# Gating branch of the second mixer: eight weight slots as seven half-size products inside the scan

## The chip, the cores and the metric

The program runs on one core of a Trainium2 chip. Its time is the device time of one execution in microseconds (us); the figure quoted for a kernel is the median of its runs. All data are 32-bit floats. The engines are named as the profile names them: PE is TensorE, DVE is VectorE, ACT is ScalarE, POOL is GpSimd, SP is SyncE, which here issues the DMAs. PE writes its products into PSUM, eight banks of 512 columns; POOL has no part in PSUM here and works on SBUF alone.

## What is computed

The reference is a chain of three transformer-like blocks on 512 tokens of width 1024. The change touches the mixer of the second block, which has two branches that read the same normalized input `x`:

```
za = x @ w_in[:, 2048:4096]            # gating branch, both halves of 1024 columns
z = gelu(za); u, v = split(z, 2)
v = group-wise layer norm of v (8 groups of 128 channels, per token)
sv = einsum('gts,bnsgd->bntgd', ws, v) + b_s
y_gmlp = u * sv

xbc = silu(causal_conv(x @ w_in[:, 6144:9216]));  xs, B, C = split(xbc)
y_ssm = chunked state-space scan of xs (32 heads of 64 channels) + skip * xs
y_ssm = groupnorm(y_ssm * silu(x @ w_in[:, 4096:6144]))
mixed = sigmoid(gate_a) * (y_gmlp @ w_proj_a) + sigmoid(gate_b) * (y_ssm @ w_proj_b);   h = h + mixed @ w_out
```

`u` is wanted with channels on the partitions, `v` with tokens on the partitions.

## The kernel before

**Weights.** A ring `weight_ring` has four slots of 1 MB. Every product of the program takes its slots in one fixed order (`WeightStream`, `Product`). `send` (L118) lets SP issue the DMA of a slot once the semaphore `used` says that the slot four places ahead of it in the order is finished; `wait_full` makes an engine wait for the landing. In the second mixer the order is dt, bc (4 slots), xs (8), gmlp_u (4), gmlp_v (4), ssm_z (8), gate_a2 and so on.

**Two forms of a product.** The plain form (`tile_pe`, L2308) takes two tiles of 128 output channels from a slot; each tile is 8 matmuls of 512 columns (L2330), and for gmlp_v 16 matmuls of 256 columns (L2321). The seven-product form (`Sevens`, L925) splits the 1024x256 weights and the 512 tokens into halves and computes seven half-size products instead of eight: 28 matmuls of 256 columns for a slot, its *job* (`JOB = 28`). In exchange POOL forms sums of quarter blocks of the weights ahead of the job (`sums_pool`, L972, four additions), in double buffers, so the sums of slot n wait until slot n-2 is used; ACT copies one half bank out of PSUM (`one_act`), and DVE makes four additions out of PSUM (`three_dve` L1041, `five_dve` L1047, `all_dve` L1055). The right-hand side needs sums of the token halves too (`Halves`: `first_sums`, and `last_sum` L919, which overwrites part of the normalized input and so must come after the last plain tile that reads it).

**The scan.** `SecondMixer.tensor` (L2372) runs 16 pairs of heads. In pair j PE does `turn_pe` (four transposes), `states_pe` (three matmuls, waits for DVE's `factors_dve` of the pair) and `outputs_pe` (waits for `weighted`, `aged`, `stated`). Behind each of the three PE does a stretch of side work, products that the scan doesn't need. The side work is counted in units of one 256-column matmul (a 512-column matmul is two units), and

```python
def share(self, slot):                      # slot 0..47, three to a pair
    total = (len(self.tiles) - self.first["xs"] - 2) * TILE + JOB
    return -(-(slot + 1) * total // (3 * SSM_PAIRS))
```

says how many units are to be done by the end of stretch `slot`. Before, the side work is 14 tiles of xs, 8 of gmlp_u, 8 of gmlp_v (16 units each) and job 0 of ssm_z: 508 units.

The other engines run the same pairs, in program order, one pair ahead where they prepare:
- SP: `spread_line(j)` (L2277) loads the decay line of pair j (buffers `ab`) once `outputs_pe` of pair j-2 is done; it stands in one queue with the slots' DMAs, one slot and one line by turns.
- POOL: `relative_pool(j)` (L2588, eight operations of 128 columns, line 2597) when that line has landed, then `weight_pool(j)` (L2601, line 2607) when ACT's exponentials of pair j are there. At j = 13 the sums of the first ssm_z slot stand behind `weight_pool(13)`, so ahead of `relative_pool(14)`.
- ACT: `decays_act(j+1)` (L2713, two exponentials) in stretch 3j+1, after the table load; activations of side tiles in between.
- DVE: in stretch 3j `factors_dve(j)` (L2940, line 2949), in 3j+1 `state_dve(j)`, in 3j+2 `aged_dve(j+1)` (L2968, line 2972), then the side work that ended in this stretch, then the skip addition `summed` of pair j (line 2818). The convolution of an xs tile is four DVE operations.

Of the kernel before, what the change touches and what calls it, by code (L numbers as in the profile page):

```python
# [924 lines left out]
class Sevens:  # L925


    H = T // 2
# [3 lines left out]
    def __init__(self, K, plans, banks, sums_at, parts_at, made=None):  # L932
        self.K, self.banks, self.sums_at, self.parts_at, self.made = K, banks, sums_at, parts_at, made
        self.slots = [(plan, k) for plan in plans for k in range(plan.slots)]
# [5 lines left out]
        self.read_all = take(self.results)  # L940

# [25 lines left out]
    def passed(self, n):  # L967

        plan, k = self.slots[n]
        return self.K.stream.used, plan.first + k + 1  # L970

    def sums_pool(self, pool, n, before_last=lambda: None):  # L972
        K, own = self.K, self.K.own_pool.of(pool)
        plan, k = self.slots[n]
        at, pairs = plan.slot_of(k) * SLOT, plan.kt // 2
# [13 lines left out]

    def left(self, plan, k, n, m, p):  # L990
        if m in (3, 5, 6):
            at = self.weight_sum(n, {5: 0, 6: 1, 3: 2}[m]) + p * P
            return self.K.work[:, at:at + P]
        i, kt = {1: (0, 0), 2: (0, 1), 4: (1, 1), 7: (1, 0)}[m]
        return plan.slot(k % WEIGHT_SLOTS)[:, 2 * p + kt, i * P:(i + 1) * P]

    def job_pe(self, pe, j, source, ready, by_pair=False):
# [3 lines left out]
        plan, c = self.jobs[j]  # L1001
        for part in range(plan.ksplit):
# [18 lines left out]
    def bank_free_pe(self, pe, j, m):  # L1021
        if m == 1:
# [8 lines left out]
    def done(self, j):  # L1031
        plan, c = self.jobs[j]
        return plan.done(c)

    def one_act(self, act, j):
        if j:
            act.wait_ge(*self.read_three(j))
        act.wait_ge(*self.one(j + 1))
# [1132 lines left out]
class SecondMixer:  # L2171
# [3 lines left out]
    ORDER = (("bc", 8), ("xs", 16), ("gmlp_u", 8), ("gmlp_v", 8))  # L2175
# [3 lines left out]
    def __init__(self, K, d, tables, X, U, plans, sums, norm):  # L2179
# [7 lines left out]
        self.dense = Sevens(K, [plans[name] for name in self.DENSE], (1, 2, 0, 7), self.weight_sums_at, [self.u_sums + 6 * T + i * HALF_BANK for i in range(4)], self.made)  # L2187
# [13 lines left out]
    def places(self):  # L2201
# [14 lines left out]
        self.weight_sums_at = (self.bt, self.bt + T, self.bt + 2 * T), (self.mask, self.acum_n, self.w_rows)  # L2216
        self.gain, self.bias, self.token_bias = (self.bt + 3 * T + i * GMLP_GROUPS * P for i in range(3))
# [6 lines left out]
    def take_signals(self):  # L2224
# [4 lines left out]
            ab0=16 * 8, ab1=16 * 8, first=20, read0=14, read1=13, read2=13, ready=24, grouped=4, copied=4, masked=4,  # L2229
# [3 lines left out]
            u_summed=2, a_summed=1, b_summed=4, out_summed=4).items()}  # L2233
# [74 lines left out]
    def tile_pe(self, pe, place):  # L2308
# [47 lines left out]
    def share(self, slot):  # L2356

        total = (len(self.tiles) - self.first["xs"] - 2) * TILE + JOB
        return -(-(slot + 1) * total // (3 * SSM_PAIRS))

    def slot_ends(self):
# [60 lines left out]
    def side_ready_pe(self, pe, name, m, p):  # L2422

        S = self.s
        if name == "ssm_z":
            if m in (1, 2, 5) and p == 0:
                bank = {1: 1, 2: 2, 5: 0}[m]
                pe.wait_ge(*self.was_read(max(place for place in range(len(self.tiles)) if place % 3 == bank)))
            if m in (6, 7) and p == 0:
                pe.wait_ge(*S["u_summed"](1 if m == 6 else 2))  # L2430
        elif name == "w_proj_a":
# [113 lines left out]
    def gpsimd(self, pool):  # L2545
# [65 lines left out]
    def scalar(self, act):  # L2611
# [21 lines left out]
        ends = self.slot_ends()  # L2633
        for slot in range(3 * SSM_PAIRS):
            j = slot // 3
            for place in ends.get(slot, []):
                if self.tiles[place][0] == "xs":
                    self.silu_act(act, place)
                else:
                    self.gelu_act(act, place)  # L2640
# [61 lines left out]
    def gelu_act(self, act, place):  # L2702
        A = self.A
        name, c = self.tiles[place]
        act.wait_ge(*self.done(place))
        if name == "gmlp_u":
            last = act.activation(A(self.gu + c * T, T), self.bank_of(place), ACT.Gelu_apprx_tanh)
        else:
            last = act.activation(A.strided(self.gv + 2 * (c % 2) * D + (c // 2) * 256, (D, 2), (1, 256)), by(self.bank_of(place), 256),
                                  ACT.Gelu_apprx_tanh)  # L2710
        last.then_inc(*self.read(place))
# [67 lines left out]
    def vector(self, dve):  # L2779
# [23 lines left out]
        ends = self.slot_ends()  # L2803
# [1832 lines left out]
```

## Time and profile before

| what | value |
|---|---|
| runs | 3657.5, 3659.45, 3660.45 us; median 3659.45 us |
| the profiled execution | 3656.66 us, of which the span of its instructions is 3654.9 us |
| PE busy | 3603.6 us, 99% of the span |
| mean granted TensorE clock | 0.997 of full speed |
| the scan (first `turn_pe` to the end of ssm_z job 0) | 1691.34 to 1962.04 us of the span |
| DVE, ACT, POOL busy over the span | 43%, 21%, 39% |

PE is the engine that sets the time nearly everywhere, so the table has to be read by PE's waits: what keeps it from its next matmul. The trace has two records for each matmul of this kernel, so "x22" in a row of the timeline is 11 matmuls of the program, that is 11 units at 256 columns.

### The profile page before, as it was taken

How to read it: one execution, taken by the hardware profiler on the slowest of the kernel's cores; microseconds unless marked ns; L12 is line 12 of the kernel's file. 1: busy time of each engine (PE TensorE's matmuls, PEld its weight loads, DVE VectorE, ACT ScalarE, POOL GpSimd, SP SyncE). 2: the span in 40 equal slices, each digit the busy share in tenths (PEclk: the TensorE clock that was granted, in tenths of full speed). 3: DMA queues.
4: the chain of work that ended last, by engine and by line, in shares of the span. 5: the costliest groups of instructions: out<-in, count | busy, mean ns of one | idle time of the engine just before them, and what ended most of it. 6: DMA issues, size and time to landing. Idle time of an engine off the chain costs nothing.

```text
span 3654.9 us, 45277 instructions
## 1 busy us (share of the span) xinstructions
PE 3603.6 (99%) x18809; PEld 2853.6 (78%) x18809; DVE 1564.1 (43%) x2392; ACT 779.2 (21%) x1403; POOL 1415.3 (39%) x1199
## 2 busy tenths in 40 slices
PE   8999999999999999999999999999999999999999
PEld 7888768675888888864568888888887467758888
DVE  3221210422446422135636633588622464358851
ACT  2000152222221100012334310100012454330000
POOL 4554200000645355414546665366640111016653
PEclk9999999999999999999999999999999999999999
DMA  4322445422342333231233222232223400023222
GB/s 134 89 84 84 82 65 73 67 47 65 63 80 82 83 90 89 86 97 61 92 99 104 81 82 92 81 92 83 85 87 102 92 24 5 6 69 93 84 84 75
DMA packets 370383, 286.27 MB, mean 78 GB/s; under 512 B 11283, under 2 KB 360083, under 8 KB 370180
## 3 DMA queue, kind: packets, MB, share of 16 engines
q1 hardware_dynamic: 369892, 283.11, 29.5%
q8 instruction: 149, 2.44, 0.3%
q14 instruction: 54, 0.44, 0.0%
q10 hardware_dynamic: 288, 0.27, 0.0%
HBM read 280.64 MB, written 2.72 MB: 78 GB/s over the span
## 4 chain that ended last, share of the span: by engine, by line
PE 95%; DVE 2%; ACT 1%; DMA 1%; issue 1%; SPq 0%; DVEq 0%; ACTq 0%
PE psum L618 43%; PE psum L1013 17%; PE psum L2330 5%; PE psum L3328 3%; PE psum L1609 2%; PE psum L1644 2%; PE psum L1398 2%; PE psum L4166 2%; PE psum L2321 2%; PE psum L1394 2%; PE psum L1430 2%; PE psum L3901 1%; PE psum L587 1%; PE psum L3412 1%; PE psum L3432 1%; PE psum L1630 1%
## 5 line engine op out<-in xcount | busy, mean ns | idle before, releaser
L618 PE MATMUL psum<-work 128*128 128x256 f32 (+1 forms) x2400 | 551.5, 381 | 0.3 <-DVE work L751 0.3
L537 POOL TENSOR_TENSOR work<-weight_ring 128x512 f32<-128x512 f32 x132 | 163.0, 1235 | 909.3 <-PE psum L618 731.5
L618 PEld LDWEIGHTS psum<-work 128*128 128x128 f32 x2400 | 455.9, 190 | 66.6 <-DVE work L751 0.7
L618 PE MATMUL psum<-work,weight_ring 128*128 128x256 f32 (+1 forms) x2080 | 481.8, 381 | 0.0
L618 PE MATMUL psum<-normalized,weight_ring 128*128 128x256 f32 (+1 forms) x2016 | 466.7, 381 | 3.2 <-DVE normalized L738 3.2
L618 PEld LDWEIGHTS psum<-work,weight_ring 128*128 128x128 f32 x2080 | 395.2, 190 | 57.2
L618 PEld LDWEIGHTS psum<-normalized,weight_ring 128*128 128x128 f32 x2016 | 382.8, 190 | 61.0 <-DVE normalized L738 4.5
L762 DVE TENSOR_TENSOR work<-work,psum 128x512 f32<-128x512 f32 (+1 forms) x100 | 68.6, 686 | 640.8 <-PE psum L618 640.8
L696 ACT ACTIVATE work<-psum 128x256 f32<-128x256 f32 (+1 forms) x100 | 38.6, 386 | 1093.7 <-PE psum L618 1093.7
L1013 PE MATMUL psum<-work,weight_ring 128*128 128x256 f32 x1088 | 252.8, 379 | 0.0
L1013 PE MATMUL psum<-work 128*128 128x256 f32 x1056 | 246.9, 379 | 0.0
L1013 PEld LDWEIGHTS psum<-work,weight_ring 128*128 128x128 f32 x1088 | 206.5, 190 | 28.0
L2330 PE MATMUL psum<-normalized,weight_ring 128*128 128x512 f32 x512 | 227.2, 595 | 0.0
L799 DVE SCALAR_TENSOR_TENSOR work<-work,vector_columns 128x510 f32<-128x510 f32 (+1 forms) x176 | 223.8, 1329 | 0.0
L1013 PEld LDWEIGHTS psum<-work 128*128 128x128 f32 x1056 | 200.6, 190 | 29.0 <-issue 1.9
L1261 POOL TENSOR_TENSOR work<-work 128x512 f32<-128x512 f32 x8 | 10.1, 1267 | 467.7 <-PE psum L1533 271.4
L542 POOL TENSOR_TENSOR work<-weight_ring,work 128x512 f32<-128x512 f32 x132 | 185.5, 1405 | 0.0
L2330 PEld LDWEIGHTS psum<-normalized,weight_ring 128*128 128x128 f32 x512 | 94.4, 190 | 107.5 <-issue 106.4
L540 POOL TENSOR_TENSOR weight_ring<-weight_ring 128x512 f32<-128x512 f32 x132 | 174.7, 1323 | 0.0
L539 POOL TENSOR_TENSOR work<-work,weight_ring 128x512 f32<-128x512 f32 x132 | 168.5, 1277 | 10.4
L982 POOL TENSOR_TENSOR work<-weight_ring 128x512 f32<-128x512 f32 x52 | 66.8, 1284 | 255.8 <-PE psum L1013 243.0
L618 PE MATMUL psum<-normalized,work 128*128 128x256 f32 (+1 forms) x672 | 159.9, 381 | 0.0
(542 smaller groups left out, 5464.1 us busy)
## 6 DMA issues: line engine op xcount, KB each, us to landing
weight_ring<-in_w_in SPq DMA_DIRECT2D x73, 1024.0 KB, 7.7
weight_ring<-in_w_ffn_in SPq DMA_DIRECT2D x88, 512.0 KB, 5.2
weight_ring<-in_ffn_w_up SPq DMA_DIRECT2D x44, 512.0 KB, 4.8
weight_ring<-in_ffn_up SPq DMA_DIRECT2D x44, 512.0 KB, 5.1
weight_ring<-in_w_ffn_out SPq DMA_DIRECT2D x16, 1024.0 KB, 5.1
weight_ring<-in_w_out SPq DMA_DIRECT2D x12, 1024.0 KB, 5.1
work<-decay_sums SPq DMA_DIRECT2D x16, 512.0 KB, 4.3
weight_ring<-in_w_proj_b SPq DMA_DIRECT2D x8, 1024.0 KB, 5.3
```

Of the source, the lines that this page charges most:

```text
L537: own(pool.tensor_tensor(s1, a21, a22, ALU.add))
L539: own(pool.tensor_tensor(s2, s1, a11, ALU.subtract))
L540: pool.tensor_tensor(a21, a11, a21, ALU.subtract)
L542: pool.tensor_tensor(s4, a12, s2, ALU.subtract).then_inc(self.weight_sums.h, 1)
L618: last = pe.matmul(K.ps[:, self.BANK[m] * T:self.BANK[m] * T + self.H], left(m, p), right(pe, m, p), start=first and p == 0, stop=last_par ...
L799: last = dve.scalar_tensor_tensor(out=acc[ct][:, n:T], in0=raw[ct][:, 0:T - n], scalar=weight[ct][n], in1=acc[ct][:, n:T], op0=ALU.mult, o ...
L1013: last = pe.matmul(self.half_bank(m), self.left(plan, k, n, m, p), source.right(m, part * pairs + p), start=first and p == 0 and m in (1, ...
L1394: last = pe.matmul(K.bank(b), w, U[:, kt * TM:kt * TM + T], start=kt == 0, stop=kt == KD - 1)
L1398: last = pe.matmul(K.bank(b + h, HALF), w, U[:, at:at + HALF], start=kt == 0, stop=kt == KD - 1)
L1430: pe.matmul(K.bank(first + t // 2, 256, P, (t % 2) * 256), U[:, kt * TM + t * P:kt * TM + (t + 1) * P], plan.slot(k)[:, kt, 0:256], start= ...
L2330: last = pe.matmul(self.bank_of(place), plan.slot(k)[:, kt, ct * P:(ct + 1) * P], src[:, kt * stride:kt * stride + T], start=kt == 0, stop ...
L3328: last = pe.matmul(K.bank(4 + n % 3), plan.slot(k)[:, kt, ct * P:(ct + 1) * P], self.U[:, kt * TM:kt * TM + T], start=kt == 0, stop=kt == ...
```

## The change

gmlp_u and gmlp_v leave the list of plain tiles and become eight jobs of the seven-product form, run as side work in the scan ahead of ssm_z's job 0. For gmlp_v the roles of the operands are exchanged so that tokens come out on the partitions (`token_job_pe`): two jobs share a pair of slots, and both slots are reported as used at the end of the second. POOL gets the weight sums of the four gmlp_u slots (behind `weight_pool` of pairs 6 to 9), of the two pairs of gmlp_v slots (behind pairs 10 and 12, operations of 1024 columns instead of 512), and `last_sum` moves from behind the scan to pair 7. The dense jobs behind the scan keep their form; their banks are renumbered from (1, 2, 0, 7) to (0, 1, 2, 7).

```diff
-    ORDER = (("bc", 8), ("xs", 16), ("gmlp_u", 8), ("gmlp_v", 8))
+    ORDER = (("bc", 8), ("xs", 16))
...
+        banks, parts = (0, 1, 2, 7), [self.u_sums + 6 * T + i * HALF_BANK for i in range(4)]
+        self.gmlp = Sevens(K, [plans["gmlp_u"], plans["gmlp_v"]], banks, self.gmlp_sums_at, parts, by_token=[plans["gmlp_v"]])
...
     def passed(self, n):
 
         plan, k = self.slots[n]
-        return self.K.stream.used, plan.first + k + 1
+        return self.K.stream.used, plan.first + (2 * k + 2 if plan in self.by_token else k + 1)
...
+    def token_sums_pool(self, pool, n):
...
+        for i in range(2):
+            plan.wait_full(pool, 2 * k + i)
+        pool.wait_ge(*self.passed(n - 2))
+        own(pool.tensor_tensor(s1, a21, a22, ALU.add))
+        own.wait()
+        own(pool.tensor_tensor(s2, s1, a11, ALU.subtract))
+        pool.tensor_tensor(s3, a11, a21, ALU.subtract)
+        own.wait()
+        pool.tensor_tensor(s4, a12, s2, ALU.subtract).then_inc(self.weight_sums.h, 1)
...
+            if p == pairs - 1 and m == 4:
+                last.then_inc(*((self.K.stream.used, 2) if t else (self.halfway.h, 1)))
...
     def side_pe(self, pe, start, stop):
         for place in range(start, stop):
             yield from self.tile_pe(pe, place)
+        for j in range(len(self.gmlp.jobs)):
+            for _ in self.gmlp.job_pe(pe, j, self.u_side, self.gmlp_ready_pe if j == 0 else lambda pe, m, p: None):
+                yield 1
         for _ in self.job_pe(pe, "ssm_z", 0):
             yield 1
...
-        total = (len(self.tiles) - self.first["xs"] - 2) * TILE + JOB
+        total = (len(self.tiles) - self.first["xs"] - 2) * TILE + (len(self.gmlp.jobs) + 1) * JOB
...
+    def job_ends(self, kinds):
+
+        first = (len(self.tiles) - self.first["xs"] - 2) * TILE
+        out = sorted((first + j * JOB + at, kind, j) for j in range(len(self.gmlp.jobs))
+                     for kind, at in dict(one=4, three=12, five=20, all=28, open=30).items() if kind in kinds)
+        return [(self.slot_of(unit), kind, j) for unit, kind, j in out]
...
+        G = self.gmlp
         for j in range(SSM_PAIRS):
             self.relative_pool(pool, j)
             self.weight_pool(pool, j)
+            if 6 <= j <= 9:
+                G.sums_pool(pool, j - 6)
+            if j == 7:
+                pool.wait_ge(*self.plans["xs"].done(7))
+                self.u_side.last_sum(pool, 0, KD // 2).then_inc(S["u_summed"].h, 1)
+            if j == 10:
+                pool.wait_ge(*S["out"](8))
+                G.sums_pool(pool, 4)
+            if j == 12:
+                pool.wait_ge(*S["out"](12))
+                G.sums_pool(pool, 5)
             if j == 13:
-                pool.wait_ge(*S["out"](12))
+                pool.wait_ge(*G.passed(4))
                 D.sums_pool(pool, 0)
-        pool.wait_ge(*self.plans["gmlp_v"].done(3))
-        self.u_side.last_sum(pool, 0, KD // 2).then_inc(S["u_summed"].h, 1)
...
+            for at, kind, job in jobs:
+                if at == slot:
+                    self.gmlp_dve(dve, kind, job)
```

**POOL, behind the operations of pair 7.** First the kernel before, from `relative_pool(8)` over `weight_pool(8)` to `relative_pool(9)`; stage_signal_27 and 28 are the landings of the decay lines, 46 is the end of `outputs_pe`, 43 ACT's exponentials.

```order
L2597 TENSOR_SCALAR work<-work 128x128 [waits stage_signal_46,stage_signal_27]
L2597 TENSOR_SCALAR work<-work 128x128 x7
L2607 TENSOR_TENSOR work<-work 128x1024 [waits stage_signal_43]
L2597 TENSOR_SCALAR work<-work 128x128 [waits stage_signal_46,stage_signal_28]
L2597 TENSOR_SCALAR work<-work 128x128 x7
```

The kernel after, from `last_sum` of pair 7 (L922) to `relative_pool(9)` (L2675; `weight_pool` is L2685 there, the four sums are L988 to L994).

```order
L922 TENSOR_TENSOR normalized<-normalized 128x4x256 [waits weight_slots_used]
L2675 TENSOR_SCALAR work<-work 128x128 [waits stage_signal_46,stage_signal_27]
L2675 TENSOR_SCALAR work<-work 128x128 x7
L2685 TENSOR_TENSOR work<-work 128x1024 [waits stage_signal_43]
L988 TENSOR_TENSOR work<-weight_ring 128x512 [waits weight_slots_used,weight_slot_full_0]
L990 TENSOR_TENSOR work<-work,weight_ring 128x512 [waits own_pool]
L991 TENSOR_TENSOR weight_ring<-weight_ring 128x4x128
L994 TENSOR_TENSOR work<-weight_ring,work 128x512 [waits own_pool]
L2675 TENSOR_SCALAR work<-work 128x128 [waits stage_signal_46,stage_signal_28]
L2675 TENSOR_SCALAR work<-work 128x128 x7
```

Between two pairs' operations there now stand operations that wait for `weight_slots_used`, a count that PE raises at the end of a slot's last job.

**PE, pairs 8 and 9.** Before, from `turn_pe(8)` (L2488) over `states_pe(8)` (L2497) to the first rows of `outputs_pe(8)` (L2511); one row is a run of like matmuls, counted once each.

```order
L2488 MATMUL psum<-identity,work 128x128 x4
L2330 MATMUL psum<-normalized,weight_ring 128x512 x6
L2497 MATMUL psum<-work 128x128 x3
L2330 MATMUL psum<-normalized,weight_ring 128x512 x5
L2511 MATMUL psum<-work 64x128 x4
L2515 MATMUL psum<-work 64x128 x2
```

After, from `turn_pe(8)` (L2556) over `states_pe(8)` (L2565) to `outputs_pe(8)` (L2579).

```order
L2556 MATMUL psum<-identity,work 128x128 x4
L1067 MATMUL psum<-work 128x256 x2
L1067 MATMUL psum<-normalized,weight_ring 128x256 x4
L1067 MATMUL psum<-normalized,work 128x256 x4
L2565 MATMUL psum<-work 128x128 x3
L1067 MATMUL psum<-work,weight_ring 128x256 x4
L1067 MATMUL psum<-normalized,weight_ring 128x256 x6
L2579 MATMUL psum<-work 64x128 x4
```

The four matmuls `psum<-work,weight_ring` behind `states_pe(8)` are the last product of gmlp_u's job 0: slot u0 is reported as used there, and not before `states_pe(8)`.

## Rows read from the trace of the kernel before

**Rows 1.** Page, part 1: busy us, share, instructions by engine.

```profile
PE 3603.6 (99%) x18809; PEld 2853.6 (78%) x18809; DVE 1564.1 (43%) x2392; ACT 779.2 (21%) x1403; POOL 1415.3 (39%) x1199
```

**Rows 2.** PE's waits, 1690 to 1965 us: in total, times, longest.

```profile
PE psum L2497 <- DVE work L2949: 3.4, 4, 1.3
```

**Rows 3.** Timeline of PE: start, length, line, operation, records, [idle before].

```profile
1862.63 5.32 PE L2330 MATMUL psum<-normalized,weight_ring 128*128 128x512 f32 x12
1867.79 0.83 PE L2497 MATMUL psum<-work 128*128 128x128 f32 x6
...
1912.08 0.60 PE L2488 MATMUL psum<-identity,work 128*128 128x128 f32 x4
1912.51 4.91 PE L2321 MATMUL psum<-weight_ring,normalized 128*128 128x256 f32 x22
1917.27 0.83 PE L2497 MATMUL psum<-work 128*128 128x128 f32 x6
1917.93 4.48 PE L2321 MATMUL psum<-weight_ring,normalized 128*128 128x256 f32 x20
1922.35 0.66 PE L2511 MATMUL psum<-work 128*64 128x128 f32 x8
...
1924.02 5.02 PE L2321 MATMUL psum<-weight_ring,normalized 128*128 128x256 f32 x22
1928.88 0.60 PE L2488 MATMUL psum<-identity,work 128*128 128x128 f32 x4
```

**Rows 4.** Timeline of POOL, late in the scan.

```profile
1895.52 5.54 POOL L2597 TENSOR_SCALAR work<-work 128x128 f32<-128x128 f32 x8 [2.12 <-DMA work<-decay_sums]
1907.84 2.36 POOL L2607 TENSOR_TENSOR work<-work 128x1024 f32<-128x1024 f32 x1 [6.78 <-ACT work L2717]
1915.23 1.26 POOL L982 TENSOR_TENSOR work<-weight_ring 128x512 f32<-128x512 f32 x1 [5.03 <-DMA weight_ring<-in_w_in]
...
1920.27 5.53 POOL L2597 TENSOR_SCALAR work<-work 128x128 f32<-128x128 f32 x8
1926.97 2.35 POOL L2607 TENSOR_TENSOR work<-work 128x1024 f32<-128x1024 f32 x1 [1.17 <-ACT work L2717]
1929.30 6.51 POOL L2597 TENSOR_SCALAR work<-work 128x128 f32<-128x128 f32 x8
...
1947.66 2.38 POOL L922 TENSOR_TENSOR normalized<-normalized 128x1024 f32<-128x1024 f32 x1 [3.87 <-PE psum L2321]
```

**Rows 5.** Timelines of ACT (first row) and DVE (the others).

```profile
1925.84 1.06 ACT L2717 ACTIVATE work<-work 128x1024 f32<-128x1024 f32 x1 [2.35 <-POOL work L2597]
...
1927.87 2.54 DVE L2972 TENSOR_TENSOR work<-work 128x1024 f32<-128x1024 f32 x1 [8.43 <-ACT work L2718]
1930.34 0.73 DVE L2818 SCALAR_TENSOR_TENSOR work<-work,psum 128x512 f32<-128x512 f32 x1
1930.99 1.27 DVE L2949 TENSOR_TENSOR work<-psum,work 128x512 f32<-128x512 f32 x2
...
1958.40 0.68 DVE L1044 TENSOR_TENSOR work<-work,psum 128x512 f32<-128x512 f32 x1
1959.12 0.69 DVE L1051 TENSOR_TENSOR work<-work,psum 128x512 f32<-128x512 f32 x1
1959.84 0.42 DVE L1053 TENSOR_TENSOR work<-work,psum 128x256 f32<-128x256 f32 x1
```

**Rows 6.** Timeline of SP's queue: when DMAs are issued.

```profile
1907.77 0.34 SPq L2283 DMA_DIRECT2D work<-decay_sums  x1
1908.15 0.43 SPq L126 DMA_DIRECT2D weight_ring<-in_w_in  x1
```

**Rows 7.** Third mixer: PE's timeline, then a window with the granted clock (0.50).

```profile
3198.17 1.53 PE L4195 MATMUL psum<-work 128*128 128x512 f32 x2 [2.07 <-DVE work L4358]
3202.11 2.04 PE L4195 MATMUL psum<-work 128*128 128x512 f32 x2 [2.41 <-DVE work L4358]
...
3199.00:3203.00 4.00, 1.59 (x2) 0.50 (x2) 2.25 (x4) 2.63 (x4) 0.00 (x0) 0.50 0.00 0
```

More of the change, by code:

```diff
@@ L940, in __init__ @@
         self.read_all = take(self.results)
+        self.halfway = take(sum(plan.slots // 2 for plan in by_token)) if by_token else None
     def job(self, plan, c=0):
@@ new lines, in token_left, with token_job_pe @@
+    def token_left(self, plan, k, n, m, p):
+        places = self.sums_at[n]
+        if m in (3, 5, 6, 7)[:len(places)]:
+            at = places[{5: 0, 6: 1, 3: 2, 7: 3}[m]][p // 2] + (p % 2) * 256
+            return self.K.work[:, at:at + 256]
+        i, kt = {1: (0, 0), 2: (0, 1), 4: (1, 1), 7: (1, 0)}[m]
+        return plan.slot((2 * k + i) % WEIGHT_SLOTS)[:, 2 * p + kt, 0:256]
+    def token_job_pe(self, pe, j, source, ready):
+        plan, c = self.jobs[j]
+        k, t = c // 2, c % 2
+        n, pairs = self.slot(plan, k), plan.kt // 2
+        for i in range(2):
+            plan.wait_full(pe, 2 * k + i)
+        for m, p in [(m, p) for m in self.ORDER for p in range(pairs)]:
+            if p == 0:
+                self.bank_free_pe(pe, j, m)
+                if m == 6:
+                    pe.wait_ge(*self.weight_sums(n + 1))
+            ready(pe, m, p)
+            last = pe.matmul(self.half_bank(m), source.right(m, p)[:, t * P:(t + 1) * P], self.token_left(plan, k, n, m, p),
+                             start=p == 0 and m in (1, 2, 5, 3), stop=p == pairs - 1, skip_group_check=True)
+            if p == pairs - 1 and m in (1, 6, 7):
+                last.then_inc({1: self.one, 6: self.three, 7: self.five}[m].h, 1)
+            if p == pairs - 1 and m == 4:
+                last.then_inc(*((self.K.stream.used, 2) if t else (self.halfway.h, 1)))
+            yield
@@ L2424, in side_ready_pe @@
         S = self.s
[L2425 to L2431, printed above, removed]
+        if name == "w_proj_a":
             if m == 1:
@@ L2636, in scalar @@
             for place in ends.get(slot, []):
[L2637 to L2640, printed above, removed]
+                self.silu_act(act, place)
+            for at, kind, job in jobs:
+                if at == slot and kind == "one":
+                    self.gmlp.one_act(act, job)
+                elif at == slot:
+                    self.gelu_act(act, job)
             if slot % 3 == 1 and j + 1 < SSM_PAIRS:
@@ L2700, in silu_act, with gmlp_at, gelu_act @@
         act.activation(at, at, ACT.Silu).then_inc(self.s["ready"].h, 1)
[L2702 to L2711, printed above, removed]
+    def gmlp_at(self, j):
+        H = HALF_BANK
+        if j < 4:
+            return [self.gu + j * 2 * T + i * H for i in range(4)]
+        at = self.gv + (j % 2) * D + (j - 4) // 2 * T
+        return [at + 2 * D * half + H * slot for slot in range(2) for half in range(2)]
+    def gelu_act(self, act, j):
+        A, S = self.A, self.s
+        act.wait_ge(*self.gmlp.read_all(j + 1))
+        at = self.gmlp_at(j)[0]
+        gate = A(at, 2 * T) if j < 4 else A.strided(at, (2 * D, 2), (1, T))
+        act.activation(gate, gate, ACT.Gelu_apprx_tanh).then_inc(S["u_open" if j < 4 else "v_open"].h, 1)
     def decays_act(self, act, j):
@@ L2802, in vector @@
         self.aged_dve(dve, 0)
-        ends = self.slot_ends()
+        ends, jobs = self.slot_ends(), self.job_ends(("three", "five", "all"))
         for slot in range(3 * SSM_PAIRS):
@@ L2812, in vector @@
             for place in ends.get(slot, []):
[L2813 to L2814 removed]
+                self.convolve_dve(dve, own, place)
+            for at, kind, job in jobs:
+                if at == slot:
+                    self.gmlp_dve(dve, kind, job)
             if slot % 3 == 2:
```

68 lines of the change are left out of this document (46 added, 22 removed).

## The prediction

> **What bounds the kernel now.** I read the busy shares first, then PE's waits, then the timelines of the scan. PE is busy 99% of the span [rows 1], so the first question is how many PE operations go away, and the second whether PE, which hardly waits now, will wait afterwards. In the scan all its waits for DVE are four short ones in front of `states_pe`, 3.4 us in total [rows 2], in the first pairs, where DVE convolves two xs tiles a pair. Late in the scan PE's rows follow each other without a gap [rows 3]; POOL, ACT and DVE show long idle times there, but they form one chain per pair that ends in PE's `states_pe`, and what counts is its slack.
>
> **PE's prices** [rows 3]. 22 records, 11 units, take 4.76 us (1912.51 to 1917.27): 0.432 us a unit. A 512-column matmul is worth two: six take 5.16 us (1862.63 to 1867.79). `turn_pe` takes 0.43, `states_pe` 0.66, `outputs_pe` 1.67, and the stretch behind each of the last two costs 0.1 more than its units (10 units in 4.42).
>
> **What is removed.** Eight slots at 32 units become eight jobs at 28: 32 units less, 32 x 0.432 = **-13.8 us**, all on PE, which sets the time here. The side work falls from 508 to 476 units, so a stretch has 9.92 units instead of 10.58, and a pair lasts 29.75 x 0.432 + 2.76 + 0.2 = 15.8 us instead of 16.8 (turn to turn, 1912.08 to 1928.88).
>
> **The chain of a pair** [rows 4, 5]. POOL's `relative_pool(j+1)` takes 5.53 us (5.54 at 1895.52). Pair 14: it ends at 1925.80; ACT's exponentials start at 1925.84, DVE's `aged` at 1927.87, the skip addition at 1930.34, `factors` at 1930.99, done at 1932.26. From the end of `relative` until `states_pe` may start: **6.5 us**. `weight_pool` starts 1.17 us behind `relative` and ends 2.35 later, 3.5 in all. New on DVE between `aged` and the skip addition are the eviction steps that fall into that stretch: a `three` is 0.72 (1958.40 to 1959.12), a `five` 1.14 (0.72 and 0.42).
>
> **What is added on POOL.** Four additions of 512 columns took 5.04 us (1915.23 to 1920.27) [rows 4]. Four of 1024 columns don't show as weight sums in the kernel before; they take at least four times the 2.35 of `weight_pool`, 9.4, and at most twice the 5.04, 10.1. The rows of equal width, 2.35 and `last_sum`'s 2.38, are the nearer, so 9.4; the other end adds 0.7 at pairs 11 and 13. The durations alone would fit. `weight_pool(13)` ended at 1910.20 and `relative_pool(14)` started at 1920.27, 10.1 us later, and PE still didn't wait: `states_pe(14)` came at 1928.88 + 5.19 = 1934.07, 1.75 after DVE was ready. So POOL may be held 11.8 us between the two, 10.8 with the shorter pair. But the sums don't start at once. Double buffers make the sums of u2 and u3 wait until u0 and u1 are used, `last_sum` waits for the last xs slot, and PE reports these *behind* `states_pe` of the same pair, long after `weight_pool` is done. Everything from there to the next `states_pe` is then one chain, and it is longer than PE's own way. By units (share is 219 at the end of stretch 21, 229, 238, 248, 258, 268, 278, 288, 298, 308 after):
>
> - Pair 8: xs ends at unit 224, 5 units into stretch 22. Chain: `last_sum` 2.4 + 5.5 + 6.5 + `three` 0.7 = 15.1. PE: 24 units 10.4 + outputs, turn and joint 2.2 = 12.6. **Stall 2.5.**
> - Pair 9: u0 ends at unit 252, 4 units behind `states_pe(8)`. Chain: 5.0 + 5.5 + 6.5 + 0.7 = 17.7. PE: 26 units 11.2 + 2.2 = 13.4. **4.3.**
> - Pair 10: u1 ends at unit 280, 2 units behind `states_pe(9)`. 17.7 against 28 units 12.1 + 2.2 = 14.3. **3.4.**
> - Pair 11: u2 ends before `states_pe(10)`, so POOL goes from `weight_pool(10)` to the long sums at once. From the end of `relative_pool(10)`: 3.5 + 9.4 + 0.9 + 5.5 + 6.5 + `three` and `five` 1.9 = 27.7. The 0.9 is what POOL loses when it starts an operation while DVE's `aged` runs: `relative` took 6.51 at 1929.30 against 5.53 [rows 4]. PE: `states_pe(10)` at 7.2, then 0.7 + 30 units 13.0 + 2.3 = 23.2. **4.5.**
> - Pair 12: nothing stands between `weight_pool(11)` and `relative_pool(12)`. None.
> - Pair 13: the sums need slot v3. SP has its DMA behind the decay line of pair 13, which waits for `outputs_pe(11)`; it goes out 0.4 later and lands 7.1 after that (1908.15 to POOL's 1915.23) [rows 4, 6]. Chain: 7.5 + 9.4 + 5.5 + 6.5 + `five` 1.1 = 30.0. PE from the end of `outputs_pe(11)`: 50 units 21.6 + 3.5 = 25.1. **4.9.**
> - Pair 14: ssm_z's first slot is sent only when v0 and v1 are both used, at unit 392, 5 units behind `turn_pe(13)`. Chain: 7.1 + 5.0 + 5.5 + 6.5 + 1.1 = 25.2. PE: 35 units 15.1 + 3.0 + the stall of 4.9 = 23.0. **2.2.**
>
> Sum **+21.8 us**. Pair 15 and the dense jobs have nothing new in front of them.
>
> **Nothing, or little.** DVE's 24 evictions (2.5 us a job) and ACT's copies lie beside PE's units; PE needs each 8 to 20 units later (over 3.5 us), and their cover is DVE's idle time (8.4 us at once in pair 14) [rows 5]. SP: the v slots leave two at a time, priced above; z1 to z3 are needed 12 us or more later. The first pairs keep their 3.4 us within 1 us, as xs tiles come a little closer to the scan's own work. Moving `last_sum` forward frees 2.4 us of POOL behind the scan, in its idle time (3.87) [rows 4]: nothing. The renumbered banks change no wait that binds.
>
> **The clock.** In the third mixer PE waited 2.07 us, worked 1.53, waited 2.41, and from 3199 to 3203 the granted clock was 0.50, that is 1.2 GHz; the two records at 3202.11 took 2.04 us against 1.53 [rows 7]. Stalls of 3.4 to 4.9 us are longer than either wait. At half clock 4 us cost PE 2. What falls into time in which PE would wait anyway costs nothing; what counts is the way to u1's end behind pair 9's stall (1.6), the way to `outputs_pe(11)` behind pair 11's (2 or a little more), and up to 1 at pair 14. 0 to 5, I take **+3**.
>
> The Trainium skill (TensorE: Matmul & The Clock Gate, section "What's actually happening") calls the low clock the default that activity releases, so a stall that idles PE should bring it back. By that rule each of the four long stalls would be followed by a slow stretch; the two sums are 3668 without and 3671 to 3673 with it. Rows 7 agree for two waits close together; no row here shows a single wait of over 4 us in a running scan.
>
> **Sum.** -13.8 + 21.8 + 3 = +11. The profiled execution of 3656.66 would become 3667.7, with its span at 3666; the median of the runs shown lies 2.8 above that execution, so 3659.45 + 11 = 3670.5, called **3671 us**.
>
> **Rivals.**
> 1. *The work fits and the waits don't bind* (the other side). It decides if POOL's sums never wait for PE behind `states_pe`, so that only durations count: 5.04 + 1.0 and 9.4 + 0.9 are below the 10.8 us that POOL may be held. Then -13.8 stands alone: 3645.7. For it: POOL is idle 5 to 7 us a pair before its waits [rows 4]. Against it: the order of PE puts the ends of u0 and u1 behind `states_pe`. 5%.
> 2. *Half the stalls.* The three waits for used slots (pairs 8 to 10) cost what I say or less, but the long sums and the landings of pairs 11, 13 and 14 are late by a few us less, because 1 MB alone lands sooner than beside a decay line. 11 us of stalls: 3657. 13%.
> 3. *No fall of the clock*: 3668, stalls as above. 22%.
> 4. *POOL slower than its rows*: each of the six chains 1 us longer, since POOL and DVE now meet more often, and the clock falls: 3677. 12%.
> 5. The forecast: 48%. That PE's saving isn't there I leave out: the order shows 28 matmuls a job.
>
> **How the numbers follow.** About 0.2% of the time, 7 us, is what a measurement of this kernel can tell from no change: 3652.1 to 3666.8. Faster is rival 1: 0.05, and 0.01 of rival 2. Same is the rest of rival 2 (0.12) and a part of rival 3, whose 3668 lies close to the bound: 0.19 together. Slower: 0.75. The range leaves out rival 1 and the lower part of 2, and takes in the bounds of the clock (0 to 5) and of the sums: 3663 to 3680.
>
> **What would show it.** PE's waits in the scan would name DVE's `factors` in front of `states_pe` six times more, 2 to 5 us each, in pairs 8, 9, 10, 11, 13 and 14, and none in pair 12; POOL's first addition of u2 and u3 would be released by PE, its sums for v3 and z0 by the DMA; and the granted clock would dip behind the longer stalls. The forecast is wrong if PE's rows are still gapless from pair 8 on, if POOL's sums start right behind `weight_pool`, or if 1024 columns take much more or less than 2.38 us.

## The result, and the profile after

| kernel | median us | runs, range | span of the profiled execution | granted clock |
|---|---|---|---|---|
| before | 3659.45 | 5, 3655.51 to 3660.45 | 3654.9 | 0.997 |
| after | 3673.48 | 5, 3672.51 to 3678.67 | 3670.7 | 0.995 |

The ratio is 1.0041, with an interval of 1.003 to 1.0051: slower, by 14 us against 11.5 in the forecast. The page of the kernel after, part 1 (busy us, share of the span, instructions):

```profile
PE 3600.2 (98%) x18873; PEld 2879.0 (78%) x18873; DVE 1581.0 (43%) x2424; ACT 779.0 (21%) x1402; POOL 1453.4 (40%) x1223
```

Against [rows 1] PE is busy 3.4 us less, not 13.8 us less, although its work shrank by 32 units, and the span is 15.8 us longer. So two things need an explanation: waits, and matmuls that took longer. PE's waits from 1680 to 1990 us (in total, times, longest), to be set beside [rows 2]:

```profile
PE psum L2565 <- DVE work L3044: 21.9, 9, 5.2
PE psum L2556 <- ACT work L2709: 2.3, 1, 2.3
```

3.4 us in four waits became 21.9 in nine, all in front of `states_pe` (L2565). The second line is the scan's first `turn_pe`; the kernel before waits 2.28 us there too. Five of the nine are new. PE's timeline (start, length, line, operation, records, idle before) at `states_pe` of pairs 8 to 11 and 13:

```profile
1829.98 1.65 PE L2565 MATMUL psum<-work 128*128 128x128 f32 x6 [2.41 <-DVE work L3044]
...
1852.08 1.65 PE L2565 MATMUL psum<-work 128*128 128x128 f32 x6 [4.31 <-DVE work L3044]
...
1873.29 0.94 PE L2565 MATMUL psum<-work 128*128 128x128 f32 x6 [2.53 <-DVE work L3044]
...
1894.15 1.17 PE L2565 MATMUL psum<-work 128*128 128x128 f32 x6 [2.97 <-DVE work L3044]
...
1932.73 1.65 PE L2565 MATMUL psum<-work 128*128 128x128 f32 x6 [5.19 <-DVE work L3044]
```

Pairs 12 and 14 have none; pair 14, undisturbed, shows PE's own pace:

```profile
1945.43 0.60 PE L2556 MATMUL psum<-identity,work 128*128 128x128 f32 x4
...
1950.18 0.83 PE L2565 MATMUL psum<-work 128*128 128x128 f32 x6
...
1955.27 0.66 PE L2579 MATMUL psum<-work 128*64 128x128 f32 x8
...
1961.37 0.60 PE L2556 MATMUL psum<-identity,work 128*128 128x128 f32 x4
...
1976.87 1.04 PE L2592 MATMUL psum<-identity,work 128*128 128x128 f32 x8
```

Turn to turn is 15.94 us (16.80 in [rows 3]), and from `states_pe` to `outputs_pe` (L2579) 5.09. The last row is the end of the scan. From the first `turn_pe` to it the scan takes 286.0 us (1690.84 to 1976.87); before it took 270.7 (1691.34 to 1962.04). The change is thus +15.3 us within the scan.

**What holds `states_pe` back.** POOL's timeline from pair 8's sums (L988 to L994) to `relative_pool(9)` (L2675) and `weight_pool(9)` (L2685):

```profile
1834.38 1.27 POOL L988 TENSOR_TENSOR work<-weight_ring 128x512 f32<-128x512 f32 x1 [7.98 <-PE psum L1067]
...
1838.18 1.26 POOL L994 TENSOR_TENSOR work<-weight_ring,work 128x512 f32<-128x512 f32 x1
1839.42 5.54 POOL L2675 TENSOR_SCALAR work<-work 128x128 f32<-128x128 f32 x8
1846.13 2.35 POOL L2685 TENSOR_TENSOR work<-work 128x1024 f32<-128x1024 f32 x1 [1.17 <-ACT work L2801]
```

and DVE's timeline behind it, from `aged` (L3067) over a `three` step (L1104) and the skip addition (L2904) to `factors` (L3044):

```profile
1847.03 2.54 DVE L3067 TENSOR_TENSOR work<-work 128x1024 f32<-128x1024 f32 x1 [12.00 <-ACT work L2802]
1849.49 0.67 DVE L1104 TENSOR_TENSOR work<-work,psum 128x512 f32<-128x512 f32 x1
1850.09 0.73 DVE L2904 SCALAR_TENSOR_TENSOR work<-work,psum 128x512 f32<-128x512 f32 x1
1850.74 1.28 DVE L3044 TENSOR_TENSOR work<-psum,work 128x512 f32<-128x512 f32 x2
```

POOL stands idle for 7.98 us because the sums of u2 go into the buffer of u0's sums, and PE is done with u0 only four units behind its own `states_pe(8)` (1829.98). Only then does POOL go through 5.0 us of sums, 5.5 of `relative_pool`, and DVE through its part, and `states_pe(9)` comes at 1852.08. PE, POOL and DVE are idle in turn; here no single engine sets the time.

**The clock.** In this execution PE worked at half speed for a while behind each of the five new stalls (other executions differ, experiment 5). Windows of all engines (busy us of PE, PEld, DVE, ACT, POOL; then the granted clock, the DMA share, GB/s), two short ones in pairs 8 and 9, then one of 10 us ahead of the stalls, five with a stall in each or just before it, and the first pairs as a whole:

```profile
1830.00:1832.00 2.00, 2.00 (x8) 1.91 (x9) 1.24 (x4) 0.00 (x0) 0.00 (x0) 0.50 0.00 0
1852.00:1856.00 4.00, 3.92 (x12) 3.47 (x13) 2.74 (x9) 0.00 (x0) 0.42 (x1) 0.50 0.00 0
1810.00:1820.00 10.00, 9.23 (x58) 6.35 (x57) 6.49 (x13) 2.48 (x4) 7.22 (x7) 1.00 0.03 6
1830.00:1840.00 10.00, 10.00 (x61) 8.63 (x62) 2.87 (x8) 2.66 (x3) 5.54 (x5) 0.84 0.00 1
1850.00:1860.00 10.00, 7.92 (x30) 6.63 (x32) 4.97 (x12) 2.72 (x3) 4.34 (x4) 0.66 0.00 0
1870.00:1880.00 10.00, 7.47 (x30) 5.90 (x28) 6.08 (x13) 2.72 (x3) 9.00 (x4) 0.83 0.01 2
1890.00:1900.00 10.00, 7.03 (x28) 5.72 (x27) 5.87 (x13) 3.90 (x5) 5.91 (x9) 0.83 0.01 2
1930.00:1940.00 10.00, 7.27 (x38) 6.29 (x40) 5.16 (x12) 2.61 (x3) 9.17 (x11) 0.83 0.00 1
1690.00:1750.00 60.00, 56.21 (x230) 28.57 (x231) 39.28 (x59) 22.38 (x24) 35.12 (x36) 1.00 0.24 79
```

0.50 is 1.2 GHz. `states_pe` to `outputs_pe` takes 6.8, 7.6, 6.9, 6.9 and 6.6 us behind the five stalls in place of 5.09 (`outputs_pe` starts at 1836.75, 1859.73, 1880.16, 1901.01 and 1939.33): **9.3 us** in all.

**The sum of the result.** -13.8 for the units, +17.4 for the five stalls, +1.1 for the early pairs (4.5 us of waits there for 3.4), +9.3 for the clock: +14.0 of the scan's +15.3. The rest can be read from the table behind the experiments: the work removed is worth 13.2 us and not 13.8 (a pair takes 15.94 us, 0.14 more than I had from the units), and PE's own time grew by 10.0 us and not 9.3. From `turn_pe` to `states_pe` PE took 4.92 us beside the wait in each of the five stalled pairs, and 4.75 in pairs without a stall.

### The profile page after: what moved, and what is told of

It reads as the page before. It is cut to its first block, busy times and chain, and to the rows that moved or that the text cites. A ratio compares the mean times of both kernels' runs of the same rounds, so it can differ in the third digit from the quotient of the medians.

```text
span 3670.7 us, 45497 instructions
## 1 busy us (share of the span) xinstructions
PE 3600.2 (98%) x18873; PEld 2879.0 (78%) x18873; DVE 1581.0 (43%) x2424; ACT 779.0 (21%) x1402; POOL 1453.4 (40%) x1223
## 4 chain that ended last, share of the span: by engine, by line
PE 93%; DVE 2%; ACT 1%; issue 1%; POOL 1%; DMA 1%; SPq 0%; DVEq 0%; POOLq 0%; ACTq 0%
PE psum L618 42%; PE psum L1067 18%; PE psum L2386 3%; PE psum L3423 3%; PE psum L1669 2%; PE psum L1704 2%; PE psum L1458 2%; PE psum L4261 2%; PE psum L1454 2%; PE psum L1490 2%; PE psum L3996 1%; PE psum L587 1%; PE psum L3507 1%; PE psum L3527 1%; PE psum L1690 1%
## 5 line engine op out<-in xcount | busy, mean ns | idle before, releaser
L618 PEld LDWEIGHTS psum<-work 128*128 128x128 f32 x2400 | 457.2, 191 | 65.3 <-DVE work L751 0.7
L618 PEld LDWEIGHTS psum<-work,weight_ring 128*128 128x128 f32 x2080 | 396.3, 191 | 56.1
L618 PEld LDWEIGHTS psum<-normalized,weight_ring 128*128 128x128 f32 x2016 | 383.9, 191 | 59.9 <-DVE normalized L738 4.4
L1067 PE MATMUL psum<-work,weight_ring 128*128 128x256 f32 x1120 | 262.4, 381 | 0.0
L1067 PE MATMUL psum<-work 128*128 128x256 f32 x1120 | 262.1, 380 | 0.0
L1067 PEld LDWEIGHTS psum<-work 128*128 128x128 f32 x1120 | 213.1, 191 | 30.2 <-issue 2.3
L1067 PEld LDWEIGHTS psum<-work,weight_ring 128*128 128x128 f32 x1120 | 214.3, 192 | 28.5
L988 POOL TENSOR_TENSOR work<-weight_ring 128x512 f32<-128x512 f32 x56 | 73.8, 1317 | 277.5 <-PE psum L1067 258.1
L2386 PE MATMUL psum<-normalized,weight_ring 128*128 128x512 f32 x384 | 170.0, 595 | 0.0
L1067 PE MATMUL psum<-normalized,weight_ring 128*128 128x256 f32 x672 | 159.2, 385 | 0.0
```

The source lines that it names most:

```text
L618: last = pe.matmul(K.ps[:, self.BANK[m] * T:self.BANK[m] * T + self.H], left(m, p), right(pe, m, p), start=first and p == 0, stop=last_par ...
L988: own(pool.tensor_tensor(s1, a21, a22, ALU.add))
L1067: last = pe.matmul(self.half_bank(m), self.left(plan, k, n, m, p), source.right(m, part * pairs + p), start=first and p == 0 and m in (1, ...
L2386: last = pe.matmul(self.bank_of(place), plan.slot(k)[:, kt, ct * P:(ct + 1) * P], src[:, kt * stride:kt * stride + T], start=kt == 0, stop ...
```

## The experiments

The theory is that a wait stands in front of `relative_pool` in POOL's order, and that idle time costs twice, by the wait and by the clock. Against it stand the sheer amount of POOL's work, and a clock that falls for another cause. The start of the scan moves by up to 4 us between executions (1690.84 to 1695.03), so beside each median I give the scan's length in the profiled execution, 270.7 before and 286.0 after. The kernel before, measured beside the first four, has a median of 3657.15, and beside the other four 3657.31.

**1. All new sums behind `relative_pool`.** The same operations with the same waits, one place later. In outline, `sums_behind(j)` standing for what the kernel after has behind `weight_pool(j)`:

```
for j in range(SSM_PAIRS):
    self.relative_pool(pool, j)
+   sums_behind(j - 1)        # j - 1 in 6 to 10, 12, 13; last_sum of 7 too
    self.weight_pool(pool, j)
-   sums_behind(j)
```

> The changed kernel with every new sum on POOL (and last_sum) moved one step: behind relative_pool of the next pair instead of in front of it, with the same waits. Theory A (what costs is that relative_pool stands behind a wait for PE's used slots or for a landing, in a chain that ends in states_pe): no wait in front of states_pe from pair 8 on, no dip of the clock, -13.8 us against before and the first pairs about 1 us worse: 3646 to 3648 us. Theory B (POOL has more work in the scan than it can do beside it, 40 us of additions): the work is the same, so it stays near 3673 us.

3646.39 us, ratio 0.9971 (0.9959 to 0.9982); the scan took 258.6. PE's waits for DVE in the scan:

```profile
PE psum L2565 <- DVE work L3056: 4.5, 4, 2.2
```

and POOL's timeline while PE is in pair 9. It shows `relative_pool(10)` (L2687), the sums of u3 and `weight_pool(10)` (L2697):

```profile
1839.26 5.64 POOL L2687 TENSOR_SCALAR work<-work 128x128 f32<-128x128 f32 x8 [0.86 <-DMA work<-decay_sums]
1846.01 1.27 POOL L988 TENSOR_TENSOR work<-weight_ring 128x512 f32<-128x512 f32 x1 [1.11 <-PE psum L1067]
...
1851.06 2.34 POOL L2697 TENSOR_TENSOR work<-work 128x1024 f32<-128x1024 f32 x1
```

The scan as one window, with the granted clock (1.00):

```profile
1690.00:1950.00 260.00, 254.00 (x1336) 177.61 (x1337) 152.49 (x239) 96.05 (x99) 179.39 (x168) 1.00 0.30 97
```

All five stalls are gone and no slow stretch is left, with POOL's work unchanged to 2 us (1455.5 busy). The sums still wait for PE, 1.11 us here, but nothing that PE needs soon stands behind them. This version beats both kernels.

**2. Only the sums of u2 and u3 behind `relative_pool`.** `sums_behind(j - 1)` for j - 1 in 8 and 9 alone.

> The changed kernel with only the sums of u2 and u3 (behind pairs 8 and 9) moved behind relative_pool of the next pair. Theory A: the stalls of 4.3 and 2.5 us in front of states_pe(9) and (10) and the slow clock behind them (2.6 and 1.8) go; the stall at pair 11 grows by 1 to 2 us, because PE arrives earlier; pairs 8 and 13 stay: about 3664 us. Theory B: 3673 us.

3668.01 us, ratio 1.0032 (1.0021 to 1.0044), scan 279.5: 4 us above what I expected. The profiled execution took 3671.72 us, 3.7 above the median, so its scan is long for this kernel. The stalls of pairs 9 and 10 went, but pair 11's grew to 7.5:

```profile
1834.02 0.94 PE L2565 MATMUL psum<-work 128*128 128x128 f32 x6 [2.43 <-DVE work L3056]
...
1889.56 1.65 PE L2565 MATMUL psum<-work 128*128 128x128 f32 x6 [7.47 <-DVE work L3056]
...
1928.65 1.65 PE L2565 MATMUL psum<-work 128*128 128x128 f32 x6 [5.32 <-DVE work L3056]
```

The wait of pair 8 is the same as in the kernel after, but here no slow stretch follows it (experiment 5 comes back to this). POOL's timeline shows why pair 11's stall grew: the long sums now wait until PE is done with u2, just ahead of `states_pe(10)` (1865.99), because without the earlier stalls POOL is there first.

```profile
1866.33 2.36 POOL L1006 TENSOR_TENSOR work<-weight_ring 128x1024 f32<-128x1024 f32 x1 [7.01 <-PE psum L1067]
```

From there 9.4 + 5.5 + 6.5 + 1.9 = 23.3 stand against PE's 15.9, a stall of 7.4. Mending one link tightened the next.

**3. PE busy while it waits.** Matmuls that nobody reads, about as long as each stall, ahead of the wait:

```
+    WARM = {8: 5, 9: 9, 10: 7, 11: 9, 13: 10, 14: 4}
...
+        if j in self.WARM:
+            pe.wait_ge(*S["stated"](j))
+            for _ in range(self.WARM[j]):
+                pe.matmul(K.bank(4, 2 * P), K.ident[:, :], K.vectors[:, 0:2 * P], start=True, stop=True)
```

> The changed kernel with 5, 9, 7, 9, 10 and 4 matmuls of 256 columns, whose result nobody reads, in front of PE's wait in states_pe of pairs 8, 9, 10, 11, 13 and 14 (0.432 us each, so shorter than the stalls they stand in). Theory A with the clock as a consequence of the idle time: the granted clock stays at 2.4 GHz, the 9.3 us that PE lost at half clock are gone, the stalls of pairs 10, 11 and 14 grow back to the 3.4, 4.5 and 2.2 us of the working: 3668 to 3670 us. Theory C (the slow stretches behind the stalls have another cause, such as waits inside the matmuls' operands): 3673 us or more, with the same slow stretches.

3669.03 us, ratio 1.0032 (1.0019 to 1.0044), scan 281.4, 4 to 6 us less than the kernel after (3673.48, and 3675.25 in experiment 5); set against the kernel before beside each, +11.9 us stands against +14.0 and +17.9. The waits, and the window in which the clock had been 0.66:

```profile
PE psum L2570 <- DVE work L3061: 5.4, 9, 0.9
```

```profile
1850.00:1860.00 10.00, 9.53 (x66) 8.05 (x66) 6.18 (x13) 2.61 (x3) 4.57 (x4) 1.00 0.00 0
```

The clock is 1.00 in all 10-us windows from 1820 to 1950. So PE's idle time is what lowers the clock there. The run also shows the stalls as they are at full clock. At 0.432 us a matmul plus the wait that was left (0.27, 0.47, 0.46, 0.52 and 0.92), they are 2.4, 4.4, 3.5, 4.4 and 5.2 us in pairs 8 to 11 and 13: 19.9 in all, where the forecast had 21.8. In pair 14 there is none. DVE's `factors` ran from 1945.35 to 1946.63, and PE came to the four matmuls only then:

```profile
1946.69 1.89 PE L2565 MATMUL psum<-vector_columns,identity 128*128 128x256 f32 x8
```

They filled nothing, so 1.7 us of this kernel's time is of my own making.

**4. More work for POOL where it has room.** Four more additions of 1024 columns behind `weight_pool(11)`, their result unused.

```
+            if j == 11:
+                for i in range(4):
+                    own(pool.tensor_tensor(self.A(self.w_t, 2 * T), self.A(self.bt, 2 * T), self.A(self.ct, 2 * T), ALU.add))
+                    own.wait()
```

> The changed kernel with four additions of 1024 columns more on POOL, right behind weight_pool(11), where nothing stood and PE didn't wait; they wait for nothing but each other. Theory A: 9.4 us of work, up to 10.3 with what the meeting with DVE costs, fit into the 10.8 us that POOL may be held, so states_pe(12) waits at most 1 us: 3673 to 3675 us. Theory B: POOL is the bound and all of it shows, 3683 us.

3674.73 us, ratio 1.0047 (1.0034 to 1.0061), scan 285.7 (286.0 without them). 10.6 us of POOL's time cost 1.09 us of PE's in pair 12, and took as much or more from pair 13's stall (3.92 for 5.19):

```profile
1892.58 10.63 POOL L2653 TENSOR_TENSOR work<-work 128x1024 f32<-128x1024 f32 x4
```

```profile
1916.44 0.94 PE L2565 MATMUL psum<-work 128*128 128x128 f32 x6 [1.09 <-DVE work L3060]
...
1936.56 1.65 PE L2565 MATMUL psum<-work 128*128 128x128 f32 x6 [3.92 <-DVE work L3060]
```

The amount of work isn't what costs. The clock fell behind only three of this kernel's stalls of 2 us or more, those of 4.34, 5.22 and 3.92 us.

**5. The kernel after again**, unchanged, beside the last three.

> The changed kernel as it is, beside the others on one chip: 1.003 to 1.005 of the kernel before, with five new stalls of 2 to 5 us, in pairs 8, 9, 10, 11 and 13.

3675.25 us, ratio 1.005 (1.0037 to 1.0063), scan 285.5. Its stalls are 2.44, 4.32, 2.02, 5.18 and 5.29. PE's rows at `states_pe` of pairs 8 and 10, and `outputs_pe(8)`:

```profile
1833.19 0.94 PE L2565 MATMUL psum<-work 128*128 128x128 f32 x6 [2.44 <-DVE work L3044]
...
1838.37 0.66 PE L2579 MATMUL psum<-work 128*64 128x128 f32 x8
...
1874.91 0.94 PE L2565 MATMUL psum<-work 128*128 128x128 f32 x6 [2.02 <-DVE work L3044]
```

`outputs_pe(8)` comes 5.18 us behind `states_pe(8)`, and `outputs_pe(10)` 5.18 behind `states_pe(10)`: no slow stretch, where the first profiled execution had 6.77 and 6.87 behind waits of 2.41 and 2.53. This also goes with how pairs 10 and 11 share their loss. With the slow stretch behind pair 10, pair 11 waits 2.97 us; without it, 5.18. In all, new stalls and slow stretches up to `outputs_pe` cost nearly the same in both executions: 17.4 + 9.3 and 19.3 + 6.8 us.

**6. The sums of v2, v3 and the first slot of ssm_z behind `relative_pool`**, j - 1 in 10, 12 and 13.

> The changed kernel with the sums of the gmlp_v slots and of ssm_z's first slot (behind pairs 10, 12 and 13) moved behind relative_pool of the next pair; the gmlp_u sums and last_sum stay in front. Theory A (each wait in front of relative_pool costs its own stall and slow stretch): the stalls of pairs 8, 9 and 10 stay (2.4, 4.3, 2.5 us, and 6.0 us of slow clock), those of 11 and 13 go: 3646.4 + 15 = 3661 to 3663 us. Theory B (amount of work): 3673 us.

3662.5 us, ratio 1.0016 (1.0007 to 1.0025), scan 273.7. Besides the first pairs' 4.5 us, only the stalls are left that start where POOL waits for a used slot (xs's last, u0 and u1): 2.44, 4.34 and 3.48 us in pairs 8, 9 and 10, for which the forecast had 2.5, 4.3 and 3.4.

**7. Experiment 1 with u2's sums alone put back in front.**

> The version with all sums behind relative_pool (3646.4 us), with only the sums of u2 put back in front of relative_pool(9). Theory A: one stall, in front of states_pe(9), of 17.7 - 13.4 = 4.3 us, and about 2.5 us at half clock behind it: 3653 us. Theory B: nothing changes, 3646 us, since the work is the same.

3653.33 us, ratio 0.999 (0.9981 to 0.9999), scan 264.9. One stall, and a slow stretch behind it: `outputs_pe(9)` comes 6.87 us behind `states_pe(9)`, not 5.09.

```profile
1850.31 0.94 PE L2565 MATMUL psum<-work 128*128 128x128 f32 x6 [4.35 <-DVE work L3056]
...
1852.74 4.51 PE L1067 MATMUL psum<-normalized,weight_ring 128*128 128x256 f32 x16
1857.18 0.66 PE L2579 MATMUL psum<-work 128*64 128x128 f32 x8
```

The stall and the slow stretch cost 4.35 + 1.78 = 6.1 us; the scan is 6.3 longer than experiment 1's, and the median 6.9 higher. Four additions of 1.27 us each cost this, by where they stand.

**8. Experiment 1 with the sums of ssm_z's first slot alone put back in front.**

> The version with all sums behind relative_pool (3646.4 us), with only the sums of ssm_z's first slot put back in front of relative_pool(14). In the changed kernel this one cost nothing, since the stall of pair 13 covered it. Theory A: alone it costs its chain, 7.1 (landing) + 5.0 + 5.5 + 6.5 + 1.1 = 25.2 us, against 18.1 us of PE: a stall of 7.1 us in front of states_pe(14), and 2 us at half clock: 3655 us. Theory B: 3646 us.

3653.88 us, ratio 0.9991 (0.9982 to 1.0), scan 265.8. Near the forecast of the total, but the stall is 5.35 us, not the 7.1 expected:

```profile
1931.28 1.65 PE L2565 MATMUL psum<-work 128*128 128x128 f32 x6 [5.35 <-DVE work L3056]
```

The landing is what I had too long: in this run the slot leaves SP at 1907.86 and POOL's first sum starts at 1913.10, 5.24 us later. In the kernel after the same slot leaves SP at 1925.41, with no other load near it, and POOL's sum starts at 1930.76, 5.35 us later; the v slot behind a decay line took 7.0 (1903.19 to 1910.22). SP's queue and POOL's sums of the kernel after:

```profile
1902.80 0.34 SPq L2348 DMA_DIRECT2D work<-decay_sums  x1
1903.19 0.43 SPq L126 DMA_DIRECT2D weight_ring<-in_w_in  x1
...
1925.41 0.37 SPq L126 DMA_DIRECT2D weight_ring<-in_w_in  x1
```

```profile
1910.22 2.36 POOL L1006 TENSOR_TENSOR work<-weight_ring 128x1024 f32<-128x1024 f32 x1 [7.90 <-DMA weight_ring<-in_w_in]
...
1930.76 1.26 POOL L988 TENSOR_TENSOR work<-weight_ring 128x512 f32<-128x512 f32 x1 [2.07 <-DMA weight_ring<-in_w_in]
```

**Stalls and slow clock together.** Of the scan's length I take off all waits in front of `states_pe`; what is left is PE's own time. The last column is the time that PE spent at a granted clock of 0.50, added up over windows of 1 us from 1685 to 1985.

| kernel | scan us | waits | left | over the 254.1 of 1 | stalls of 2 us or more, pair 8 on | us at half clock |
|---|---|---|---|---|---|---|
| before | 270.7 | 3.4 | 267.3 | 13.2 | 0 | 0 |
| 1 all behind | 258.6 | 4.5 | 254.1 | 0 | 0 | 0 |
| 8 only z0 | 265.8 | 9.8 | 256.0 | 1.9 | 1 | 3 |
| 7 only u2 | 264.9 | 7.1 | 257.8 | 3.7 | 1 | 7 |
| 6 v and z moved | 273.7 | 14.7 | 259.0 | 4.9 | 3 | 10 |
| 2 two u moved | 279.5 | 18.0 | 261.5 | 7.4 | 3 | 17 |
| 5 after again | 285.5 | 23.7 | 261.8 | 7.7 | 5 | 17 |
| 4 more POOL work | 285.7 | 23.5 | 262.2 | 8.1 | 5 | 17 |
| after | 286.0 | 21.9 | 264.1 | 10.0 | 5 | 20 |

The first row is the work that the change removes: 13.2 us for 13.8 forecast. The other rows have the same needed work. There PE's own time grows by about half of the time at half clock, as it must for an engine that works through most of it. The number of stalls is a poorer guide: the two profiled executions of the kernel after have five each, and differ by 2.3 us.

In experiments 2, 3 and 7 one slow stretch lies in the first pair. The first `turn_pe` waits 2.28 us for ACT in every kernel, and the side work behind it took 4.46 us in the kernel after and 6.15 in experiment 2:

```profile
1691.31 4.46 PE L2386 MATMUL psum<-normalized,weight_ring 128*128 128x512 f32 x10
```

```profile
1695.33 6.15 PE L2386 MATMUL psum<-normalized,weight_ring 128*128 128x512 f32 x10
```

`states_pe(0)` comes 7.10 us behind `turn_pe` in both, since the wait for DVE in front of it shrinks by as much, from 2.18 us to 0.48. That is why the first pairs wait 2.8 us in these three traces and 4.5 in the other traces that have the change: the same loss, once as slow work and once as a wait.

## Why the prediction was right, and where it was not

- **The saving, -13.8: held.** Experiment 1, which has it without new stalls, has a scan 12.1 us shorter (258.6 for 270.7) and a median 10.8 lower. The waits of the early pairs take back 1.1 (the prediction allowed 1 either way and put in nothing), and 0.6 is work that took longer than its units.
- **The chain as the price: held, and it is the cause.** Moving the sums and `last_sum` by one place, waits and work unchanged, is worth 27 us of the median (experiment 1 against the kernel after). Rival 1, by which only durations count, is refuted by experiments 1, 4 and 7 together.
- **The stalls, pair by pair.** Measured 2.41, 4.31, 2.53, 2.97, none, 5.19 and none for 2.5, 4.3, 3.4, 4.5, none, 4.9 and 2.2. Pairs 8, 9, 12 and 13 held within 0.3. Pairs 10, 11 and 14 were put too high as they stand in the trace, 17.4 in all for 21.8, but not as chains: with the clock kept up (experiment 3) pairs 10 and 11 are 3.5 and 4.4. POOL's sums in pair 9's slow stretch took their usual 1.27 us (1855.58), so only PE comes late by a slow stretch, and it waits less at the next point. Pair 14's 2.2 were an error of their own: there is no stall at full clock either, because the load landed in 5.2 us there (sent at 1923.28, used at 1928.51) and not in 7.1. The `three` in the chain was 0.60 for 0.72.
- **The clock, +3 with bounds 0 and 5: the term that was mis-sized.** It is 9.3 us by the stretches from `states_pe` to `outputs_pe` in one profiled execution of the kernel after and 6.8 in the other. I counted slow stretches behind long stalls alone, and of these only what lay ahead of the next point that binds. Taken as I had defined it, on top of full stalls, the term is 17.4 + 9.3 - 19.9 = 6.8 us. With the unneeded 1.7 us taken off experiment 3, the kernel after exceeds it by 5.8 to 6.3 in the scans and by 6.2 to 7.9 in the medians (3.8 to 7.7 when each median is set against the kernel before beside it). Most of these readings are above my upper bound of 5.
- **The total, +11 for +14: in part luck.** The clock was short by 3.8 us and the first pairs by 1.1, and the stalls too high by 1.9, since pair 14's 2.2 never came. Without that error on the other side the forecast would have been 5 us short.
- **The room for POOL was put too high.** Experiment 4 held POOL for 10.6 us, inside the 10.8 of the working, and PE still waited 1.09. (The slack in front of `states_pe(14)` in the kernel before is also 1.81 us, 1934.07 less 1932.26, and not 1.75.) No stall of the forecast rests on it, only that pair 12 has none, which held.
- **Rival 2, half the stalls:** its mechanism, a faster landing of 1 MB alone, is real, but for pair 14 only. **Rival 3, no fall of the clock,** said 3668; experiment 3 made that kernel and it took 3669.03, of which 1.7 were unneeded matmuls. In the kernel after the clock did fall. **Rival 4, a slower POOL:** the u sums took 5.0 us and the v sums 9.4 (1870.93 to 1880.30), as priced. POOL was 1.0 slower where one of its operations met DVE's `aged` (the first sum at 1806.13 took 2.26 us for 1.26), not everywhere.

What I missed in the kernel before is how its links depend on each other. Experiment 2 is the plain case: with two waits gone, POOL reached the next wait sooner and lost there what it had won. The worth of such a move must be worked out on the new schedule, not taken off the old sum.

Left open: why the clock falls behind one wait of some 2.4 us and not behind the same wait in the next execution.

## What to carry to other kernels

In an in-order queue ask of each new wait what stands behind it and who needs that next: four additions of 1.27 us, on an engine that is idle 60% of the time, cost 7 us in front of `relative_pool` and nothing behind it. Where the new work's condition comes from the bound engine itself, put it behind the operation which that engine needs next, and work out the whole chain anew after each such move. A TensorE that sets the time and waits in mid-stream can also pay for it in clock: here each of the fifteen waits of 2.9 us or more (pair 8 on, all traces) was followed by a slow stretch, which took 1.5 to 3.1 us up to `outputs_pe`. If a stall can't be removed, unread matmuls that fill it keep the clock up, which here won back 4 to 6 of 27 us; where there is no stall they only cost.

## What the runs showed of the hardware that I had not expected

- **A short wait can lower the clock, and the same wait can leave it up.** The 2.41 us wait in pair 8 was followed by 0.50 (1830 to 1832), and the 2.53 us one in pair 10 by a slow stretch. The six other waits of 2.0 to 2.5 us in these places (2.43 or 2.44 in pair 8 of experiments 2, 4, 5 and 6, 2.00 and 2.02 in pair 10 of experiments 4 and 5) left the clock at 1.00. The 2.28 us wait of the first `turn_pe` is in all ten traces, and three have a fall behind it. In [rows 7] two waits stood close together; here single ones, 20 us apart, sufficed. The Trainium skill (TensorE: Matmul & The Clock Gate, section "What's actually happening") calls the low clock the default that activity releases. Experiment 3 agrees, since matmuls whose product nobody reads kept it at 1.00 from pair 8 on; the waits above show that not every idle time of over 2 us brings it back.
- **A load of 1 MB landed in 5.35 us alone** (5.24 in experiment 8) and in 7.0 beside the decay line of 512 KB, from issue to the first operation that uses it.
- **DVE's `aged` stood until POOL's operation beside it had ended.** It took 2.54 us beside `weight_pool` and 1.61 where it started late beside it (its rows at 1847.03 and 1901.80), and in both it ended 1.1 us behind the end of `weight_pool` (1848.48 and 1902.33). In experiment 1 two more took 3.14 and 2.83 us and ended 1.1 behind POOL's too. A POOL operation that followed at once then took 1.0 longer. POOL's loss didn't reach PE in the kernel after. DVE's is part of the 6.5 us from the end of `relative_pool` to `states_pe`, and so of every stall: by these rows some 1.4 us of the 2.54 are waiting, which is an estimate that no run here tests.
